# Eight units of the first projection taken by quarters of their rows, in two sets of four, beside the modulation blocks; the rows' norm summed and applied earlier and in pieces

## The chip, the cores and the metric

The kernel runs on one core of a Trainium2 chip. The metric is the device time of one execution in microseconds (us). Engines are written as in the profile: PE is TensorE (PEld its weight loads), DVE is VectorE, ACT is ScalarE, POOL is GpSimd, SP is SyncE; SPq and ACTq are the DMA issues of SP and ACT. "Granted clock" is TensorE's clock as a share of its full speed.

## The reference, cut to what matters

The program is one step of a decoder layer for 288 tokens (256 of a prompt, 32 of eight samples), width 2048. What the change touches is its first part:

```python
mod = silu(c) @ w_ada + b_ada                    # six parts of 2048: sh1, sc1, g1, sh2, sc2, g2
h = rmsnorm(x, norm1_g) * (1 + sc1) + sh1        # needs the first two parts of mod
z = h @ w_in                                     # 2048 -> 3072: u_lru, u_gate, u_pool
...                                              # conv + gated recurrence on u_lru, pooling on u_pool, gate on u_gate
x = x + g1 * (mixed @ w_out)
h2 = rmsnorm(x, norm2_g) * (1 + sc2) + sh2
x = x + g2 * peer(h2)                            # a sum over 16384 experts, by far the longest part
```

All is float32 to the accuracy of the reference; the kernel splits each factor of a product into a high and a low part and adds three products (high by high, high by low, low by high).

## The kernel before, in words

**Units.** Weights come as a stream of 1 MB pieces of 128 partitions x 2048 numbers, called units. The list `FRONT` (line 53) holds the units up to the query projection, in PE's order. A `blk` unit (m, b, k) carries rows 512k to 512k+511 of one 512-wide column block b of the modulation part m (scale is 1, shift is 0); four of them make one block, and there are eight blocks, 32 units, at the head of the list. An `ada` unit carries one 128-row piece of a later part of the modulation. A `z` unit n carries 128 output columns of `w_in` over all 2048 rows; an `o` unit the same of `w_out`, a `q` unit of the query projection. The first eight z units give u_pool, the next eight u_lru, the last eight u_gate.

**Work of a unit.** `blk` and `ada` units are "plain": PE reads them as they land, eight matmul records of 32 columns by 512. After four `blk` units (`block_unit`) ACT copies the sums out (`rows`, line 1190), PE folds them (`fold_rows`, line 1551), and DVE adds the bias (`mod_block`, line 663). A z unit is split first: ACT writes its high part `w_hi` (`hi`, line 1169), DVE the rest `w_lo` (`lo`, line 602), two slots each. PE then makes 16 + 16 products with the high part and 16 with the low part into one PSUM bank (`project`, lines 1482, 1483, 1488), and DVE copies the bank out.

**Activations.** The normalised rows are made in four quarters of 512 of the 2048 model columns: DVE scales and shifts a quarter (`prompt_rows`, `sample_rows`, lines 623, 618, 619), ACT makes its high part (`high_quarter`, line 1203), DVE its low part (`rows_low`, line 630), which raises the semaphore `alo_ready`. Quarter q needs blocks 2q and 2q+1. The sum of squares is one matmul (`sums`, line 1494) behind the eleventh `blk` unit, from which ACT takes the root (`stats`, line 1182), DVE the inverse (line 634), and then multiplies all of x by it in one instruction (line 674).

**Before the blocks are done**, only z units 0 and 1 are begun: their weights have places of their own (`own_raw`), and three of their four quarters are put between the last `blk` units (`quarter_part`, lines 1561, 1562, 1568); the fourth follows behind the blocks.

**Transfers.** SP issues all units in the order of `ISSUES`, each behind a wait for its place. Split units and `blk` units go round a ring of four places, `raw`; the place of a plain unit is free when PE has done it, that of a split unit when DVE has written its low part. `ada` units up to the o units use two places in `x`, which is not needed in that stretch (`AUX`; issue at line 497). The loop over the front on SP is lines 490 to 522.

**Behind the blocks** PE takes z units with one or two `ada` units between them, and beside them the products of the pooling branch and of the recurrence (lines 1597, 1606, 1607, 1501), then the o units, the q units and the experts. DVE's and ACT's loops over the same units hold their other work at unit numbers that are counted from the z units' places (`POOL_AT`, `CONV_AT`, `LRU_AT` and others).

## Time and profile before

| | us |
|---|---|
| median of 3 runs | 2300.39 |
| their range | 2298.23 to 2301.57 |
| the profiled execution | 2297.98 |
| its span, first to last instruction | 2296.2 |

In the profile a line of instructions gives start, length, engine, line and operation, what is written and read, the shapes and the count; in brackets the idle time of the engine before it and what ended it. Matmul records are pipelined, so the sum of single lengths is more than the busy time. PE is busy for 97% of the span; the exceptions lie at the very start, up to about 124 us, and around 350 and 455 us.

### The profile page before, as it was taken

What the parts mean: (1) busy time and instruction counts of PE and PEld (TensorE: products, weight loads), DVE (VectorE), ACT (ScalarE), POOL (GpSimd) and SP (SyncE); (2) the same over time, 40 slices, a digit from 0 to 9 for tenths busy, and PEclk for the clock granted to TensorE, in tenths of its full rate; (3) what the DMA queues carried; (4) which work ended last, traced back from release to release, by engine and by line L of the source; (5) the groups of instructions that cost most, each with busy time, mean ns of one, the idle gap of its engine ahead of it and who ended that gap; (6) DMA issues with size and microseconds to landing.
All of it is one profiled execution on the core that took longest, in us unless ns stands there. A gap on an engine that the chain in (4) does not pass through costs nothing.

```text
span 2296.2 us, 39200 instructions
## 1 busy us (share of the span) xinstructions
PE 2227.5 (97%) x16895; PEld 2108.0 (92%) x16895; DVE 1461.4 (64%) x1986; ACT 849.4 (37%) x768; POOL 18.3 (1%) x60
## 2 busy tenths in 40 slices
PE   5899999999999999999999999999999999999997
PEld 1378788799999999999999999999999999999996
DVE  4236685643788877899994334466566666665668
ACT  1132442332334333554544333333333333333333
POOL 0000000000000000000000000000000000000000
PEclk8799999999999999999999999999999999999998
DMA  9987668766345554666566556665566555555542
GB/s 374 393 334 319 254 256 332 291 240 258 136 168 201 195 183 173 210 237 221 199 222 223 189 204 224 239 207 207 204 222 229 207 206 206 206 206 205 207 163 81
DMA packets 118284, 518.42 MB, mean 226 GB/s; under 512 B 8464, under 2 KB 45712, under 8 KB 62864
## 3 DMA queue, kind: packets, MB, share of 16 engines
q1 hardware_dynamic: 72048, 432.71, 52.0%
q10 hardware_dynamic: 45968, 82.17, 9.9%
q8 instruction: 97, 1.59, 0.3%
q0 software_dynamic: 144, 1.73, 0.2%
q14 instruction: 27, 0.22, 0.0%
HBM read 474.28 MB, written 41.99 MB: 225 GB/s over the span
## 4 chain that ended last, share of the span: by engine, by line
PE 91%; DMA 5%; DVE 3%; ACTq 1%; ACT 1%; issue 0%; DVEq 0%; SPq 0%
PE ps L1482 15%; PE ps L1483 15%; PE ps L1488 15%; PE ps L1741 11%; PE ps L1749 11%; PE ps L1742 11%; DMA raw<-in_w_stream_dram 4%; PE ps L1521 2%; PE ps L1712 2%; PE ps L1561 2%; PE ps L1562 2%; PE ps L1568 2%; DMA x<-in_w_stream_dram 1%; PE ps L1542 1%; DVE w_lo L602 1%; PE ps L1688 0%
## 5 line engine op out<-in xcount | busy, mean ns | idle before, releaser
L1482 PE MATMUL ps<-act_hi,w_hi 128*128 128x288 f32 x2624 | 712.5, 299 | 0.8 <-ACT w_hi L1169 0.7
L1483 PE MATMUL ps<-act_lo,w_hi 128*128 128x288 f32 x2624 | 705.9, 296 | 0.0
L602 DVE TENSOR_TENSOR w_lo<-raw,w_hi 128x2048 fp32r<-128x2048 f32 x196 | 448.5, 2288 | 301.5 <-ACT w_hi L1169 289.7
L1741 PE MATMUL ps<-gw_hi,w_hi 128*128 128x288 f32 x2048 | 548.2, 296 | 1.9 <-ACT w_hi L1169 1.9
L1742 PE MATMUL ps<-gw_lo,w_hi 128*128 128x288 f32 x2048 | 547.6, 296 | 0.0
L1482 PEld LDWEIGHTS ps<-act_hi,w_hi 128*128 128x128 f32 x2624 | 493.6, 188 | 20.2 <-issue 19.8
L1169 ACT ACTIVATE w_hi<-raw 128x2048 fp32r<-128x2048 f32 x212 | 405.6, 1914 | 255.6 <-DMA raw<-in_w_stream_dram 117.4
L1483 PEld LDWEIGHTS ps<-act_lo,w_hi 128*128 128x128 f32 x2624 | 493.4, 188 | 0.3
L1741 PEld LDWEIGHTS ps<-gw_hi,w_hi 128*128 128x128 f32 x2048 | 386.9, 189 | 2.1 <-ACT w_hi L1169 2.1
L1742 PEld LDWEIGHTS ps<-gw_lo,w_hi 128*128 128x128 f32 x2048 | 386.3, 189 | 0.0
L1488 PE MATMUL ps<-act_hi,w_lo 128*128 128x288 f32 x2624 | 374.7, 295 | 0.0
L1488 PEld LDWEIGHTS ps<-act_hi,w_lo 128*128 128x128 f32 x2624 | 356.9, 188 | 0.1
L1749 PE MATMUL ps<-gw_hi,w_lo 128*128 128x288 f32 x2048 | 294.0, 296 | 0.0
L1116 DVE TENSOR_TENSOR acc<-acc,ps 128x288 f32<-128x288 f32 x240 | 108.9, 454 | 279.6 <-PE ps L1749 279.3
L1749 PEld LDWEIGHTS ps<-gw_hi,w_lo 128*128 128x128 f32 x2048 | 279.8, 188 | 0.0
L609 DVE TENSOR_TENSOR w_lo<-raw,w_hi 128x2048 fp32r<-128x2048 f32 x112 | 255.9, 2285 | 4.6 <-DVE acc L1116 4.3
L1352 ACT ACTIVATE acc<-ps 128x288 f32<-128x288 f32 x128 | 52.5, 411 | 482.2 <-PE ps L1488 482.2
L1177 ACT ACTIVATE w_hi<-raw 128x2048 fp32r<-128x2048 f32 x96 | 184.0, 1917 | 81.3 <-PE ps L1742 80.1
L1384 ACT ACTIVATE gw_hi<-prod 128x288 fp32r<-128x288 f32 x128 | 55.6, 444 | 384.4 <-DVE prod L1068 374.8
L1034 DVE TENSOR_TENSOR mix<-mix,csil 128x1024 bf16<-128x1024 bf16 x108 | 125.8, 1220 | 1.2
L1542 PE MATMUL ps<-raw,csil 128*32 128x512 f32 x256 | 50.2, 878 | 30.9 <-DMA raw<-in_w_stream_dram 30.9
L1367 ACT ACTIVATE mix<-ps 128x512 f32<-128x512 f32 x72 | 71.2, 1097 | 2.5 <-PE ps L1712 2.0
(195 smaller groups left out, 1399.4 us busy)
## 6 DMA issues: line engine op xcount, KB each, us to landing
raw<-in_w_stream_dram SPq DMA_DIRECT2D x372, 1024.0 KB, 4.9
x<-in_w_stream_dram SPq DMA_DIRECT2D x32, 1024.0 KB, 7.8
gelus<-acc ACTq DMA_DIRECT2D x16, 1152.0 KB, 5.7
gates_dense<-mix ACTq DMA_DIRECT2D x18, 1024.0 KB, 8.0
gates_in<-gates_dense ACTq DMA_DIRECT2D x16, 1152.0 KB, 8.6
act_hi<-gelus ACTq DMA_DIRECT2D x15, 1152.0 KB, 13.1
mix<-in_w_stream_dram SPq DMA_DIRECT2D x4, 1024.0 KB, 8.3
x<-in_x_dram ACTq DMA_DIRECT2D x1, 2304.0 KB, 12.1
```

The source lines that it names most:

```text
L602: V.tensor_tensor(w_lo[:, s, :], raw_of(u), w_hi[:, s, :].bitcast(F), ALU.subtract).then_inc(lo_ready, 1)
L609: V.tensor_tensor(w_lo[:, s, :], raw_of(n), w_hi[:, s, :].bitcast(F), ALU.subtract).then_inc(lo_ready, 1)
L1034: n = V.tensor_tensor(one2[:, s, j * BT:(j + 1) * BT], hot, parts[:, j, BT * i:BT * i + BT].unsqueeze(2).to_broadcast([P, BT, P]), ALU.mult)
L1116: n = V.tensor_tensor(acc[:, c, :], acc[:, c, :], bank(2 + c % 4, T), ALU.add)
L1169: nc.scalar.activation(w_hi[:, s, :], raw_of(u), ACT.Copy).then_inc(hi_ready, 1)
L1177: nc.scalar.activation(w_hi[:, place(n) % SPL, :], raw_of(n), ACT.Copy).then_inc(hi_ready, 1)
L1482: mm(bank(b, T), w_hi[:, s, w], act_hi[:, c, :], start=c == 0, stop=False)
L1483: n = mm(bank(b, T), w_hi[:, s, w], act_lo[:, c, :], start=False, stop=False)
L1488: n = mm(bank(b, T), w_lo[:, s, w], act_hi[:, c, :], start=False, stop=c == DC - 1)
L1741: mm(bank(2 + b, T), w_hi[:, s, w], gw_hi[:, par, e, :], start=e == 0, stop=False)
L1742: n = mm(bank(2 + b, T), w_hi[:, s, w], gw_lo[:, par, e, :], start=False, stop=False)
L1749: n = mm(bank(2 + b, T), w_lo[:, s, w], gw_hi[:, par, e, :], start=False, stop=e == EG - 1)
```

## The change

- The order of the front is new. Behind the third of the eight blocks and each later one stands one unit `("zq", g, q)`: quarter q of the rows of four z units, set g being z units 4g to 4g+3. Six of the eight `zq` units lie among the `blk` units, the last two behind three `ada` units; z units 8 to 23 follow. Behind each of z units 8 to 17 stand two `ada` units, behind 18 to 22 one. One `ada` unit that stood ahead of the o units now stands among the q units.
- A `zq` unit is one 1 MB transfer into the ring `raw`, in pieces of 2 KB as a `blk` unit's (`quarters_of`). ACT and DVE split it as any other unit. PE makes 48 products into four PSUM banks, 12 for each z unit (`four_quarters`), under waits for the quarter's `alo_ready` and for the banks.
- After each of the first six `zq` units DVE copies or adds the four banks to a sum in SBUF, `zpart` (`keep_part`, 24 instructions); after the last two it adds bank and `zpart` into `pcat` (16 instructions, where 16 copies stood).
- z units 0 and 1 lose their places of their own, and `quarter_part` its use in the front.
- The sum of squares goes behind the seventh `blk` unit (from the eleventh), and the multiplication by the inverse norm is four instructions in place of one.
- The load of the pooling weights on ACT and the three small ACT operations of `soft_exponents` move to other places behind the blocks.

```diff
 _ada = [("ada", m, k) for m in range(2, 6) for k in range(DC)]
-FRONT = [("blk", m, b, k) for b in range(4) for m in (1, 0) for k in range(4)]
+FRONT = []
+for _b in range(4):
+    for _g in range(2):
+        FRONT += [("blk", 1 - _g, _b, k) for k in range(4)]
+        if _b:
+            FRONT.append(("zq", _g, _b - 1))
...
-_then(3)
-_then(2, ("z", 0), ("z", 1))
-for _n in range(2, NZ):
-    _then(1 + _n % 2 if 2 < _n < 20 else 0, ("z", _n))
+_then(2)
+_then(1, ("zq", 0, 3))
+_then(2, ("zq", 1, 3))
+for _n in range(8, NZ):
+    _then((2 if _n < 18 else 1) if _n < 23 else 0, ("z", _n))
 _then(2)
...
 M0 = len(FRONT)
-_z, _out, _q = ([FRONT.index((k, n)) for n in range(m)] for k, m in (("z", NZ), ("o", DC), ("q", DC)))
-SPECIAL = (_z[0], _z[1], _q[0], _q[1])
+BLK = [u for u in range(M0) if FRONT[u][0] == "blk"]
+ZQ = [u for u in range(M0) if FRONT[u][0] == "zq"]
+_out, _q = ([FRONT.index((k, n)) for n in range(DC)] for k in ("o", "q"))
+_z = 4 * ZQ[6:7] + 4 * ZQ[7:] + [FRONT.index(("z", n)) for n in range(8, NZ)]
+SPECIAL = (_q[0], _q[1])
 ZP = NZ + 2 * DC
...
-AUX = [u for u in range(2 * DC + 1, _out[0]) if plain(u)]
+AUX = [u for u in range(BLK[-1] + 1, _out[0]) if plain(u)]
+FIRST = BLK[-1] + 1
 XRAW = 2
...
-    if u in _z[2:]:
+    if u in _z[10:]:
         return _z[_z.index(u) - 2] - 0.5
+    if u in (ZQ[6], ZQ[7], _z[8], _z[9]):
+        return {ZQ[6]: ZQ[5] + 0.5, ZQ[7]: ZQ[6] - 0.5, _z[8]: ZQ[7] - 0.5, _z[9]: ZQ[7] + 0.5}[u]
     return {_out[0]: _z[22] - 0.5, _out[1]: _z[23] - 0.5}.get(u, u)
...
         modrow = view(carve(512), 512)
-        own_raw = {_z[0]: view(ra_o, 2048), _z[1]: view(ra_o + 2048, 2048), _q[0]: view(wts_o, 2048), _q[1]: view(gate_o, 2048)}
+        zpart = view(ra_o, 8, T)
+        own_raw = {_q[0]: view(wts_o, 2048), _q[1]: view(gate_o, 2048)}
...
                 sp.dma_start(own_raw[u], w_stream[row(u)]).then_inc(own_in[u], 16)
+            def quarters_of(u, r, q):
+                sp.dma_start(raw[:, slot(u), :].rearrange("p (k n) -> p k n", n=512),
+                             w_stream[r:r + 4, :, 512 * q:512 * q + 512].rearrange("k p n -> p k n")
+                             ).then_inc(raw_in[slot(u)], 16)
...
                         sp.wait_ge(lo_ready, lows(old))
-                if u == 24:
-                    own(_z[0])
-                    own(_z[1])
                 if u == _out[2]:
...
                 if k[0] == "blk":
-                    r = ORDER.index(("ada", k[1], 4 * k[3]))
-                    sp.dma_start(raw[:, slot(u), :].rearrange("p (k n) -> p k n", n=512),
-                                 w_stream[r:r + 4, :, 512 * k[2]:512 * k[2] + 512].rearrange("k p n -> p k n")
-                                 ).then_inc(raw_in[slot(u)], 16)
+                    quarters_of(u, ORDER.index(("ada", k[1], 4 * k[3])), k[2])
+                elif k[0] == "zq":
+                    quarters_of(u, ORDER.index(("z", 4 * k[1])), k[2])
                 else:
...
             mod_block(1)
+            def keep_part(g, q):
+                i = 2 * q + g
+                dve.wait_ge(pe_unit, ZQ[i] + 1)
+                if q:
+                    dve.wait_ge(zpart_ready, 4 * (i - 1))
+                for n in range(4):
+                    p = zpart[:, 4 * g + n, :]
+                    if q:
+                        V.tensor_tensor(p, p, bank(n, T), ALU.add).then_inc(zpart_ready, 1)
+                    else:
+                        V.tensor_copy(p, bank(n, T)).then_inc(zpart_ready, 1)
             inv_std(1, rstd[:, 0, :])
-            link(V.tensor_tensor(work2, x[:, :, :], rstd[:, 0, :].unsqueeze(1).to_broadcast([P, DC, T]), ALU.mult))
+            for q in range(NQ):
+                c = quarter_of(q)
+                ch.done(V.tensor_tensor(work2[:, c, :], x[:, c, :], rstd[:, 0, :].unsqueeze(1).to_broadcast([P, DC // NQ, T]), ALU.mult))
+            ch.wait()
             for q in range(NQ):
                 if q:
                     mod_block(2 * q)
+                    lo(ZQ[2 * q - 2])
+                    keep_part(0, q - 1)
                     mod_block(2 * q + 1)
...
                 sample_rows(q, work2, scale1, mod[:, 0])
+                if q:
+                    lo(ZQ[2 * q - 1])
                 rows_low(q, work2, 0)
-                if q == 2:
-                    lo(_z[0])
-                    lo(_z[1])
+                if 0 < q < NQ - 1:
+                    keep_part(1, q - 1)
             dve.wait_ge(alo_ready, L1)
...
             at_unit(LAST + 1, lambda: lo(_out[1]))
-            for u in range(2 * DC, _out[0]):
+            for u in range(BLK[-1] + 1, _out[0]):
                 kind = FRONT[u - 1]
-                if kind[0] == "z" and kind[1] < 16:
+                if kind[0] == "zq" and kind[2] < NQ - 1:
+                    keep_part(kind[1], kind[2])
+                elif kind[0] == "zq":
+                    dve.wait_ge(pe_unit, u)
+                    dve.wait_ge(zpart_ready, 8 * (NQ - 1))
+                    for n in range(4 * kind[1], 4 * kind[1] + 4):
+                        V.tensor_tensor(pcat[:, n, HIST:PAT], zpart[:, n, 0:SEQ], bank(n % 4, SEQ), ALU.add)
+                        V.tensor_tensor(by_seq(pcat, PAT, PS)[:, n, :, HIST:], zpart[:, n, SEQ:T].rearrange("p (b t) -> p b t", t=NS),
+                                        bank(n % 4, NB * NS, SEQ).rearrange("p (b t) -> p b t", t=NS), ALU.add).then_inc(bank_free[n % 2], 1)
+                elif kind[0] == "z" and kind[1] < 16:
                     n = kind[1]
-                    dst, start, step = (pcat, PAT, PS) if n < 8 else (ucat, CAT, CS)
                     dve.wait_ge(pe_unit, u)
-                    V.tensor_copy(dst[:, n % 8, step - NS:step - NS + SEQ], bank(n % 2, SEQ))
-                    V.tensor_copy(dst[:, n % 8, start:start + NB * step].rearrange("p (b k) -> p b k", k=step)[:, :, step - NS:],
+                    V.tensor_copy(ucat[:, n % 8, CW - 1:CAT], bank(n % 2, SEQ))
+                    V.tensor_copy(by_seq(ucat, CAT, CS)[:, n % 8, :, CW - 1:],
                                   bank(n % 2, NB * NS, SEQ).rearrange("p (b t) -> p b t", t=NS)).then_inc(bank_free[n % 2], 1)
...
                     f()
-                if not plain(u) and u != _z[0]:
+                if not plain(u):
                     lo(next_split(u))
...
             def block_rows(j):
-                act.wait_ge(pe_unit, 4 * j + 4)
+                act.wait_ge(pe_unit, BLK[4 * j + 3] + 1)
                 rows(j)
...
             act.dma_start(hist, hist_d).then_inc(in_hist, 16)
-            block_rows(2)
             high_quarter(0, 0)
-            block_rows(3)
-            high_quarter(1, 0)
-            block_rows(4)
-            block_rows(5)
-            high_quarter(2, 0)
-            hi(_z[0])
-            hi(_z[1])
-            block_rows(6)
-            block_rows(7)
-            high_quarter(3, 0)
+            for q in range(1, NQ):
+                block_rows(2 * q)
+                hi(ZQ[2 * q - 2])
+                block_rows(2 * q + 1)
+                hi(ZQ[2 * q - 1])
+                high_quarter(q, 0)
...
             at_unit(_z[20] + 1, gate_gelu)
-            at_unit(_z[3], soft_exponents)
-            for u in range(2 * DC, _out[0]):
-                if not plain(u) and u != _z[0]:
+            at_unit(_z[9], soft_exponents)
+            for u in range(BLK[-1] + 1, _out[0]):
+                if not plain(u):
                     hi(next_split(u))
...
                     hi(_out[1])
-                if u == _z[7]:
+                if u == _z[8]:
                     act.dma_start(poolw, poolw_d).then_inc(in_poolw, 16)
...
+            def four_quarters(u, g, q):
+                s, i = place(u) % SPL, 2 * q + g
+                pe.wait_ge(std_ready, 1)
+                pe.wait_ge(alo_ready, q + 1)
+                pe.wait_ge(hi_ready, place(u) + 1)
+                cut = [(n, c, slice(512 * n + P * c, 512 * n + P * c + P)) for n in range(4) for c in range(4)]
+                for n, c, w in cut:
+                    if c == 0 and i == 7:
+                        pe.wait_ge(bank_free[n % 2], n // 2 + 1)
+                    elif c == 0 and i:
+                        pe.wait_ge(zpart_ready, 4 * (i - 1) + n + 1)
+                    mm(bank(n, T), w_hi[:, s, w], act_hi[:, 4 * q + c, :], start=c == 0, stop=False)
+                    m = mm(bank(n, T), w_hi[:, s, w], act_lo[:, 4 * q + c, :], start=False, stop=False)
+                m.then_inc(pe_hi, 1)
+                pe.wait_ge(lo_ready, lows(u))
+                for n, c, w in cut:
+                    m = mm(bank(n, T), w_lo[:, s, w], act_hi[:, 4 * q + c, :], start=False, stop=c == 3)
+                m.then_inc(pe_unit, 1)
             pe.wait_ge(fold_ready, 1)
-            for u in range(2 * DC):
-                block_unit(u, u // 4, u % 4)
-                if u == 10:
+            for u in range(BLK[-1] + 1):
+                if u in ZQ:
+                    four_quarters(u, *FRONT[u][1:])
+                    continue
+                j, k = divmod(BLK.index(u), 4)
+                block_unit(u, j, k)
+                if BLK.index(u) == 6:
                     sums(1, rstd[:, 1, :], 2)
-                if u % 4 == 3:
-                    fold_rows(u // 4)
-                if 25 <= u < 31:
-                    quarter_part(_z[u % 2 ^ 1], u % 2 ^ 1, (u - 25) // 2, 0)
+                if k == 3:
+                    fold_rows(j)
...
                 extra[LRU_AT[c]] = extra.get(LRU_AT[c], []) + [lambda c=c: lru_mm_of(c)]
-            for u in range(2 * DC, _out[0]):
+            for u in range(BLK[-1] + 1, _out[0]):
                 kind = FRONT[u]
...
                     ada_unit(u, kind[1], kind[2])
-                elif kind[1] < 2:
-                    quarter_part(u, kind[1], 3, 0)
+                elif kind[0] == "zq":
+                    four_quarters(u, *kind[1:])
                 else:
...
                     project(u, place(u), kind[1] % 2)
...
```

## Rows read from the trace of the kernel before

**Rows 1.** The page: parts 1 and 2.

```profile
span 2296.2 us, 39200 instructions
PE 2227.5 (97%) x16895; PEld 2108.0 (92%) x16895; DVE 1461.4 (64%) x1986; ACT 849.4 (37%) x768; POOL 18.3 (1%) x60
...
PEclk8799999999999999999999999999999999999998
DMA  9987668766345554666566556665566555555542
```

**Rows 2.** Busy time by stage, us; PEclk is the granted clock.

```profile
core 0: us, PE busy (x) PEld busy (x) DVE busy (x) ACT busy (x) POOL busy (x), PEclk, DMA share, GB/s
44.00:92.40 48.40, 34.09 (x164) 11.86 (x156) 22.54 (x33) 9.80 (x10) 0.00 (x0) 0.61 1.05 391
92.40:113.67 21.27, 19.84 (x150) 11.60 (x148) 2.64 (x10) 1.62 (x3) 0.00 (x0) 1.00 1.03 395
113.67:115.94 2.27, 0.00 (x1) 0.03 (x1) 1.36 (x1) 0.73 (x1) 0.02 (x1) 1.00 0.92 357
115.94:119.40 3.46, 3.46 (x14) 3.46 (x15) 0.13 (x1) 1.11 (x1) 3.21 (x18) 0.51 0.95 369
...
124.10:317.80 193.70, 191.15 (x1356) 160.33 (x1354) 123.85 (x175) 73.64 (x63) 3.64 (x5) 1.00 0.75 295
...
350.00:2296.20 1946.20, 1921.92 (x14877) 1889.46 (x14877) 1273.79 (x1719) 746.13 (x675) 9.93 (x27) 0.99 0.59 208
```

**Rows 3.** PE in order of time, among the blocks.

```profile
46.76 1.06 PE L1542 MATMUL ps<-raw,csil 128*32 128x512 f32 x8
50.17 1.08 PE L1542 MATMUL ps<-raw,csil 128*32 128x512 f32 x8 [2.34 <-DMA raw<-in_w_stream_dram]
...
66.43 1.06 PE L1542 MATMUL ps<-raw,csil 128*32 128x512 f32 x8 [1.17 <-DMA raw<-in_w_stream_dram]
...
97.03 1.08 PE L1551 MATMUL ps<-fold,mix 128*128 128x32 f32 x8 [0.72 <-ACT mix L1190]
```

**Rows 4.** The chain that ended last: start, length, what.

```profile
128.59 2.08 PE ps L1488 x16
134.99 2.12 PE ps L1488 x16
137.11 1.85 PE ps L1521 x16
...
315.73 2.11 PE ps L1488 x16
```

**Rows 5.** ACT and DVE in order of time, the norm and the first quarter.

```profile
32.92 1.28 ACT L1182 ACT_TABLE_LOAD   x1
43.83 0.50 ACT L1182 ACTIVATE rstd<-ps,epsc 128x288 f32<-128x288 f32 x1 [9.62 <-PE ps L1494]
...
54.54 1.36 DVE L630 TENSOR_TENSOR act_lo<-mix,act_hi 128x1152 fp32r<-128x1152 f32 x1 [1.23 <-ACT act_hi L1203]
```

**Rows 6.** Groups by line, 124 to 318 us, and one of the page.

```profile
L602 DVE TENSOR_TENSOR w_lo<-raw,w_hi 128x2048 fp32r<-128x2048 f32 x22 | 50.2, 2284 | 7.1 <-ACT w_hi L1169 4.5 <-issue 2.4
L1169 ACT ACTIVATE w_hi<-raw 128x2048 fp32r<-128x2048 f32 x22 | 42.1, 1913 | 55.0 <-PE ps L1483 51.5 <-issue 3.5
...
L1116 DVE TENSOR_TENSOR acc<-acc,ps 128x288 f32<-128x288 f32 x240 | 108.9, 454 | 279.6 <-PE ps L1749 279.3
```

**Rows 7.** Single transfers at 0.7, 100.9, 138.2, 138.5 and 139.0 us; last column issue to landing.

```profile
raw<-in_w_stream_dram SPq DMA_DIRECT2D x1, 1024.0 KB, 5.4
raw<-in_w_stream_dram SPq DMA_DIRECT2D x1, 1024.0 KB, 6.3
x<-in_w_stream_dram SPq DMA_DIRECT2D x1, 1024.0 KB, 4.7
raw<-in_w_stream_dram SPq DMA_DIRECT2D x1, 1024.0 KB, 8.3
x<-in_w_stream_dram SPq DMA_DIRECT2D x1, 1024.0 KB, 10.3
```

**Rows 8.** SP's issues in order of time.

```profile
138.17 0.33 SPq L497 DMA_DIRECT2D x<-in_w_stream_dram  x1
138.54 0.43 SPq L522 DMA_DIRECT2D raw<-in_w_stream_dram  x1
139.03 7.92 SPq L497 DMA_DIRECT2D x<-in_w_stream_dram  x2
```

**Rows 9.** Waits between 123 and 340 us: total, times, longest.

```profile
PE ps L1521 <- DMA x<-in_w_stream_dram: 3.2, 4, 1.2
```

More of the change, by code:

```diff
@@ L415, in hybrid_step @@
         csil_ready = sem("csil_ready")
+        zpart_ready = sem("zpart_ready")
         sq_ready, stat_ready, std_ready = sem("sq_ready"), sem("stat_ready"), sem("std_ready")
```

## The prediction

> **What bounds the kernel now.** I read the page first: PE is busy for 2227.5 us of 2296.2 [rows 1], so time can come only from PE's idle or slow stretches. Its clock line shows the weak place: the first two of the 40 slices. Next the table by stage [rows 2]. From 350 us on PE is busy 1921.9 of 1946.2 us at full clock: nothing there depends on the front but its start. From 124.1 to 317.8, the z units, PE is busy 191.15 of 193.7, while the transfers run at 295 GB/s: this stretch is PE's. From 44 to 92.4 it is the other way round: the DMA share is over 1, 391 GB/s, and PE has 34.1 us of work in 48.4 at a granted clock of 0.61. There the blocks' weights set the pace. In order of time [rows 3], PE waits for nearly each `blk` unit; the units at 50.17 and 66.43 are the 14th and 20th of the stream, so one takes 16.26/6 = 2.71 us to come, and PE needs 1.0 of it at full clock. PE has room, and the change puts 4.5 more z units' worth of products into it (six `zq` units against 1.5 z units).
>
> **The sum is made by two points:** X, where PE has done the sixth `zq` unit, and what remains from there to the end of the last z unit, which is now at 315.73 + 2.11 = 317.84 [rows 4].
>
> **What remains.** A z unit takes 6.44 us: low products end at 130.67 and 137.11, with one z unit between [rows 4]. A `zq` unit has the same 48 products. Two `ada` units take 1.85 [rows 4], so 0.95 is taken for one. From 124.1 the old order has 22 z and 26 `ada` units to the end of the last z, in 193.7 us; the new order has from X 16 z, 2 `zq` and 30 `ada`. So 193.7 - 4 x 6.44 + 4 x 0.95 = 171.7 us, pooling and recurrence unchanged in it.
>
> **X.** The first `zq` is the 13th transfer. The 13th `blk` runs at 46.76 and the next lands at 50.17 with the history's load ahead of it; that load moves forward with the norm, so I place the landing at 50.17 - 2.71 = 47.5. ACT's high part takes 1.91 [rows 6]: start 49.6. From then on a cycle repeats: one `zq`, four `blk`, a fold. The ring has four places, and the next `zq` goes into the place of the first `blk` *behind* the present `zq`. PE takes in order, so that `blk` cannot be read until the `zq` is done. Hence: `zq`, one `blk` (1.0), issue to landing, high part (1.91), next `zq`. The three other `blk` and the fold (0.72 wait and 1.08, [rows 3]) lie beside the transfer.
> - Issue to landing is not shown for a lone transfer in 2 KB pieces. A lone one in long pieces took 4.7, the first of the kernel 5.4, one behind a queue 6.3 [rows 7]. The queue is empty here, and followers are issued 1 us apart: I take 5.1, near the first two, and keep 4.7 and 6.3.
> - PE then idles some 2.4 us ahead of each `zq`, behind a wait of 0.7 and a fold. In the trace 2.27 us without a matmul were followed by 3.46 us at 0.51, the lower of the two levels (1.2 GHz), though PE was never idle in them [rows 2]: a loss of 3.46 x 0.49 = 1.70 us. I take it in each of the six, 0 and twice that as bounds. `zq` = 8.14.
> - Four hand-overs between engines: 0.3 by the gaps in the rows' times, an estimate.
>
> The cycle is 8.14 + 1.0 + 5.1 + 1.91 + 0.3 = 16.45 us, against 5 x 2.71 = 13.55 for the transfers alone: the ring, not the rate, would bound. X = 49.6 + 5 x 16.45 + 8.14 = 140.0, and the last z ends at 140.0 + 171.7 = 311.7, which is 6.1 us earlier.
>
> The Trainium skill ("DMA: Bandwidth & Descriptors", Anatomy of one DMA) gives a transfer 2.0 us fixed plus its bytes at 436 GB/s, an estimate of 4.4 us for 1 MB; the sum would be 5 x 0.7 = 3.5 us earlier by it. The rows are longer, 4.7 at least.
>
> **What is added and hidden.**
> - *Norm.* ACT's root cannot come before the copy of block 1 and its table load end at 32.92 + 1.28 = 34.2, against 43.83; from there to the first low quarter it is 54.54 + 1.36 - 43.83 = 12.1 [rows 5], so `alo_ready` is at 46.3, ahead of the 49.6 at which the weights are split. Without the move it would be 55.9, 6 us late for the first `zq`. Four multiplications for one cost three starts of DVE, inside those 3 us.
> - *`keep_part`.* 24 instructions of about 0.45 us by the accumulation of a 288-column bank [rows 6], 1.8 a unit. Among the blocks the banks are wanted again only 8 us later; behind them two `ada` units (1.85) lie between, and the first bank needs 0.45. DVE is busy under half of that stretch [rows 2]. Uncovered it would be 0.45 for each of six, 2.7. The last 16 additions replace copies of the same size.
> - *DVE's `lo` and ACT's `hi`* of six units move forward (2.28 and 1.91 each [rows 6]). `lo` of the second set stands behind the fold, the scaling and the shift, ends about 7 us after the fourth `blk`, and PE wants it 4.3 + 1.7 us after the `zq` starts: not late.
> - *SP and POOL.* The ring's waits are those counted in X; POOL's history copies wait for the last low quarter, which comes some 7 us behind the last `blk` (140.0 - 16.45 + 4 = 127.6), near 135; the pooling sums that need them start behind the eighth `zq`, 2 x 6.44 and three `ada` behind X, near 156.
> - *Pairs of `ada` units.* Each z of 8 to 17 now has two beside it, in two places of `x`. Issued as the last pair is done, a pair and a ring unit queue as at 138.17, 138.54 and 139.03 [rows 8], and these landed at 142.9, 146.8 and 149.3. The second of a pair is wanted 1.85 + 6.44 = 8.3 us after the first issue; the middle one landed 8.7 after. That is a late 0.4 in the pairs with no pooling or recurrence product beside them, and the pooling weights now load together with the pooling state's store. PE waits 3.2 us for `x` today [rows 9]; I add 1.0, with 0 and 5.6 (two bare pairs by 11.2 - 8.3 each) as ends.
> - *One `ada` unit* moves behind the o units, where PE is the bound: 1.0.
>
> **Sum.** 6.1 - 1.0 - 1.0 = 4.1 us less: 2293.9 for an execution like the profiled one (2297.98). That one lies 2.4 below the median of the runs, 2300.39; against the median I forecast 2296.3.
>
> **Rivals.**
> - *A, the clock holds and the ring turns faster.* With no loss of clock and 4.7 to land, the cycle is 6.44 + 1.0 + 4.7 + 1.91 + 0.3 = 14.35, X = 49.6 + 71.75 + 6.44 = 127.8, the last z ends at 299.5: 18.3 less 2.0, so 16.3 earlier, 2284. For it: PE would be busy some 80% of a cycle, and the clock held from 92.4 to 113.67 at 93% [rows 2]. Against: the fall after 2.27 idle us.
>   The Trainium skill ("TensorE: Matmul & The Clock Gate", What's actually happening) makes the lower clock the state of an engine that has been idle, so that a gap with a fold in it would not lower it; by that rule A is the time. The trace disagrees with so mild a reading: it fell after 2.27 us.
> - *B, PE itself becomes the bound of the front (slower).* From 44 to 92.4 PE was 70% busy and had 0.61 of the clock [rows 2]. If each `zq` runs at half clock for twice as long, its loss is 3.4, the cycle 18.15, X = 49.6 + 90.75 + 9.84 = 150.2, the last z at 321.9: 4.1 + 2.0 = 6.1 later, 2306.5. It decides from a cycle of 17.1 us on: there 41.3 + 6 x 17.1 + 171.7 (X written in cycles) comes within 2.0 of 317.84. Against: within a `zq` nothing makes PE pause.
> - *C, the gain is given back behind the blocks.* With the pairs of `ada` units at their far end (5.6 for 1.0) 4.6 us are lost again and the time stays: 2300.9. For it: the landings of 139.03. Against: pooling and recurrence products fill eight of the ten pairs.
>
> **How the numbers follow.** What a measurement here can tell from no change is 0.2%, 4.6 us. Forecast 0.45, its own range 2291 to 2301 (loss of clock 1.2 to 2.2, landing 4.9 to 5.5); it lies at the edge, 0.20 faster and 0.25 same. A 0.25, faster. B 0.18, slower but for 0.01. C 0.12, 0.10 same and 0.02 slower. Together faster 0.45, same 0.36, slower 0.19. The range goes a little past A's 2284, to 2283, and to B's 2306.
>
> **What would show it.** Right: `zq` units start every 16 to 17 us with 2 us of idle PE before each, the first 3 us of each at the lower clock, the DMA share below 1 in each cycle, the sixth `zq` ending near 140 and the last z near 312, `x` waits of 4 us behind. Wrong: a cycle near 14 with the clock at 1.00 (A), over 17 (B), long waits of L1521 for `x` (C), PE waiting in `four_quarters` for `zpart` or `alo_ready` (a cover I took as whole), or time moved elsewhere than before 318 us.

## The result and the profile after

The changed kernel takes 2309.29 us (median of 5, 2308.4 to 2310.2) against 2300.66 for the kernel before (5 runs on the same chip): a ratio of 1.0038, interval 1.0026 to 1.0049. It is 8.6 us slower, where 4.1 us faster was forecast, and lies outside the range. The profiled execution took 2308.40 us, its span is 2306.6.

The page of the changed kernel, parts 1 and 2, as [rows 1]:

```profile
span 2306.6 us, 39230 instructions
PE 2224.9 (96%) x16895; PEld 2117.8 (92%) x16895; DVE 1471.1 (64%) x2013; ACT 848.7 (37%) x768; POOL 18.2 (1%) x60
...
PEclk8889999999999999999999999999999999999998
DMA  9897777767345554666566556665556655555542
```

PE is busy for 2.6 us less (it was 2227.5) in a span that is 10.4 longer, so it is idle for 13.0 us more. Busy time does not tell the whole, since products at the lower clock count as busy too. The clock line shows where: three weak slices at the head instead of two. The changed kernel by stage, with columns as in [rows 2]:

```profile
core 0: us, PE busy (x) PEld busy (x) DVE busy (x) ACT busy (x) POOL busy (x), PEclk, DMA share, GB/s
44.00:124.00 80.00, 63.50 (x397) 49.87 (x395) 27.76 (x49) 15.81 (x13) 0.00 (x0) 0.76 0.86 311
44.00:144.40 100.40, 80.10 (x511) 63.35 (x512) 37.23 (x63) 21.17 (x17) 5.10 (x18) 0.78 0.84 309
144.40:190.00 45.60, 39.81 (x281) 31.05 (x282) 31.55 (x53) 12.66 (x10) 0.70 (x1) 0.93 0.88 350
190.00:235.00 45.00, 43.59 (x284) 33.74 (x283) 21.84 (x43) 9.93 (x7) 0.00 (x0) 1.00 0.73 291
...
280.00:315.00 35.00, 32.37 (x240) 28.30 (x239) 23.28 (x19) 23.67 (x17) 0.44 (x2) 1.00 0.85 329
...
360.00:2306.00 1946.00, 1920.02 (x14885) 1888.06 (x14885) 1274.00 (x1719) 745.67 (x676) 9.94 (x27) 1.00 0.59 209
```

Three stretches have most of the idle or slow PE: up to 144.4 (44 to 124 is also given by itself, for comparisons below), from there to 190, and 280 to 315. The long rest is as it was. The chain that ended last, in the changed kernel (start, length, what), gives the start of the first `zq` unit, one cycle of the front, then the end of the sixth `zq` unit, then that of the last z unit:

```profile
49.53 0.58 PE ps L1630
...
58.56 1.04 PE ps L1580 x8
59.62 5.13 DMA raw<-in_w_stream_dram
64.77 1.92 ACT w_hi L1212
66.69 0.25 issue
66.94 0.58 PE ps L1630
...
75.81 1.04 PE ps L1580 x8
...
144.38 1.85 PE ps L1559 x16
...
324.87 2.11 PE ps L1526 x16
```

One `blk` unit on PE frees the place (1.04), the transfer takes 5.13 from its issue, ACT splits it in 1.92, and the next `zq` starts at 66.94 and ends at 75.81. The six `zq` units take 9.03, 8.87, 8.80, 8.80, 8.79 and 8.69 in this chain, 8.83 in the mean. X is 144.38 and the last z ends at 326.98 (317.84 before [rows 4]). PE in order of time in that cycle; in brackets the idle time before:

```profile
58.49 3.64 PE L1580 MATMUL ps<-raw,csil 128*32 128x512 f32 x32
62.85 1.08 PE L1589 MATMUL ps<-fold,mix 128*128 128x32 f32 x8 [0.72 <-ACT mix L1233]
66.94 0.58 PE L1630 MATMUL ps<-act_hi,w_hi 128*128 128x288 f32 x1 [3.01 <-ACT w_hi L1212]
67.31 0.44 PE L1631 MATMUL ps<-act_lo,w_hi 128*128 128x288 f32 x1
67.55 0.44 PE L1630 MATMUL ps<-act_hi,w_hi 128*128 128x288 f32 x1
```

Products that start 0.24 us apart are at the lower of the two levels (1.2 GHz); at full clock they are 0.13 to 0.14 apart. Each of the six `zq` begins so.

Behind X, PE waits as follows in the changed kernel (total, times, longest):

```profile
PE ps L1559 <- DMA x<-in_w_stream_dram: 5.7, 2, 2.9
PE ps L1520 <- ACT w_hi L1212: 2.6, 1, 2.6
PE ps L1539 <- ACT mix L1295: 1.4, 1, 1.4
PE ps L1666 <- ACT mix L1274: 0.8, 1, 0.8
```

PE in order of time, the same kernel, at the second wait for `x`:

```profile
175.88 1.94 PE L1559 MATMUL ps<-x,csil 128*32 128x512 f32 x8 [2.89 <-DMA x<-in_w_stream_dram]
```

That `ada` unit takes 1.94 instead of 0.99 to 1.07: the granted clock is 0.50 from here to about 181. In the same stretch of the kernel before, 124.1 to 317.8, the only wait was 2.1 us for `x`:

```profile
PE ps L1521 <- DMA x<-in_w_stream_dram: 2.1, 3, 1.1
```

### The profile page after: what moved, and what is told of

Same layout as the page of the kernel before. It is cut to its first block, busy times and chain, and to the rows that moved or that the text cites. A ratio compares the mean times of both kernels' runs of the same rounds, so it can differ in the third digit from the quotient of the medians.

```text
span 2306.6 us, 39230 instructions
## 1 busy us (share of the span) xinstructions
PE 2224.9 (96%) x16895; PEld 2117.8 (92%) x16895; DVE 1471.1 (64%) x2013; ACT 848.7 (37%) x768; POOL 18.2 (1%) x60
## 4 chain that ended last, share of the span: by engine, by line
PE 89%; DMA 4%; DVE 4%; ACT 2%; ACTq 1%; issue 1%; SPq 0%; DVEq 0%
PE ps L1520 14%; PE ps L1521 14%; PE ps L1526 14%; PE ps L1801 11%; PE ps L1809 11%; PE ps L1802 11%; DMA raw<-in_w_stream_dram 3%; PE ps L1772 2%; PE ps L1559 2%; PE ps L1599 2%; PE ps L1606 1%; PE ps L1600 1%; PE ps L1630 1%; PE ps L1631 1%; ACT w_hi L1212 1%; DMA x<-in_w_stream_dram 1%
## 5 line engine op out<-in xcount | busy, mean ns | idle before, releaser
L1520 PE MATMUL ps<-act_hi,w_hi 128*128 128x288 f32 x2528 | 688.5, 299 | 3.4 <-ACT w_hi L1212 3.4
L1521 PE MATMUL ps<-act_lo,w_hi 128*128 128x288 f32 x2528 | 682.1, 297 | 0.0
L1520 PEld LDWEIGHTS ps<-act_hi,w_hi 128*128 128x128 f32 x2528 | 476.6, 189 | 22.0 <-issue 20.8
L1521 PEld LDWEIGHTS ps<-act_lo,w_hi 128*128 128x128 f32 x2528 | 476.5, 188 | 0.3
L1526 PE MATMUL ps<-act_hi,w_lo 128*128 128x288 f32 x2528 | 359.6, 295 | 0.0
L1526 PEld LDWEIGHTS ps<-act_hi,w_lo 128*128 128x128 f32 x2528 | 343.4, 188 | 0.0
L1077 DVE TENSOR_TENSOR mix<-mix,csil 128x1024 bf16<-128x1024 bf16 x108 | 125.8, 1220 | 1.2
L1630 PE MATMUL ps<-act_hi,w_hi 128*128 128x288 f32 x128 | 46.0, 374 | 15.2 <-ACT w_hi L1212 15.2
```

Source lines behind the costliest of these rows:

```text
L1077: n = V.tensor_tensor(one2[:, s, j * BT:(j + 1) * BT], hot, parts[:, j, BT * i:BT * i + BT].unsqueeze(2).to_broadcast([P, BT, P]), ALU.mult)
L1520: mm(bank(b, T), w_hi[:, s, w], act_hi[:, c, :], start=c == 0, stop=False)
L1521: n = mm(bank(b, T), w_hi[:, s, w], act_lo[:, c, :], start=False, stop=False)
L1526: n = mm(bank(b, T), w_lo[:, s, w], act_hi[:, c, :], start=False, stop=c == DC - 1)
```

## The experiments

Each edit is made to the changed kernel. Letters in the expectations: R, the ring sets the cycle of the front; K, the lower clock in the `zq` units is what made it long; S, transfers behind the blocks are what PE waits for; G, among them the pooling weights are at fault. "Before" is the first kernel, run on the same chip. The runs were made in three groups, each on a chip of its own: the first four edits (before: 2301.11), the next four (2302.36) and the last three (2301.25). Each ratio is to the before of its group; differences of microseconds between groups, and to the 2309.29 of the change, are good to one or two us.

**A place of its own for the `zq` weights.** The transfer then waits only for the low part of the `zq` unit before.

```diff
+        zraw = view(ra_o + 8 * T, 2048)
...
-                if rank(u) >= RAW:
+                if u in ZQ:
+                    if u != ZQ[0]:
+                        sp.wait_ge(lo_ready, lows(ZQ[ZQ.index(u) - 1]))
+                elif rank(u) >= RAW:
```

> The weights of all eight zq units go to a place of their own, so that the next zq unit's transfer no longer waits for the blk unit behind the present one. Theory R (the ring of four, read in PE's order, sets the cycle of 17.2 us): the cycle falls to what the transfers alone need, 5 x 2.71 = 13.6 us, the idle time ahead of each zq unit from 3.0 us to 1.5 or less, the sixth zq unit ends near 49.5 + 5 x 13.6 + 8 = 125 us instead of 144.4, and the kernel gains 15 to 20 us on the changed one (some 2290 us). Rival P (PE at the lower clock sets it): the cycle stays above 16.5 us and the time within 4 us of 2309.

Measured: 2304.70, ratio 1.0015 (1.0006 to 1.0024), 4.6 us better than the change. PE in order of time in this kernel (in the numbering of its lines, L1639 is a `zq` product, L1568 an `ada` unit):

```profile
79.89 0.58 PE L1639 MATMUL ps<-act_hi,w_hi 128*128 128x288 f32 x1 [0.92 <-ACT w_hi L1221]
94.29 0.37 PE L1639 MATMUL ps<-act_hi,w_hi 128*128 128x288 f32 x1 [0.93 <-ACT w_hi L1221]
...
132.95 1.93 PE L1568 MATMUL ps<-x,csil 128*32 128x512 f32 x8 [4.20 <-DMA x<-in_w_stream_dram]
...
165.54 1.93 PE L1568 MATMUL ps<-x,csil 128*32 128x512 f32 x8 [3.53 <-DMA x<-in_w_stream_dram]
```

`zq` units start 13.4 to 15.6 us apart, 14.4 in the middle, and X is 128.7, 15.7 earlier. So the ring did set the cycle. A part of the gain is the clock, since the gaps are shorter: the five `zq` units behind the first take 6.6 to 8.1 us. But some two thirds were given back behind X, and the gain of 15 to 20 us that was expected did not come: the `x` waits are 9.8 us, four in number, and each of these `ada` units runs at half clock. The first comes because SP issues the next two `ada` transfers only at 125.8, behind the seventh `zq`, whose place must first be free.

**The pooling weights loaded earlier**, among the blocks, away from the pooling state's store.

```diff
-                if u == _z[8]:
-                    act.dma_start(poolw, poolw_d).then_inc(in_poolw, 16)
...
+                if q == 1:
+                    act.dma_start(poolw, poolw_d).then_inc(in_poolw, 16)
```

> Only the load of the pooling weights is moved, from behind the eighth zq unit to about 70 us, where the transfers have idle time. Theory G (two loads and a store collide with the pairs of ada units at 158 to 178 us): the two waits for x of 2.83 and 2.89 us fall to 2 us or less in all, the clock stays at 1.00 there, and 3 to 6 us are gained (2303 to 2306 us). Rival Q (two places in x are too few for two ada units to each z unit, whatever else is in flight): the waits stay over 4 us in all and the time within 2 us of 2309.

Measured: 2310.58, 1.0036 (1.0022 to 1.005): no gain. PE in order of time in this kernel shows one long wait where two were:

```profile
162.57 1.06 PE L1559 MATMUL ps<-x,csil 128*32 128x512 f32 x8 [0.18 <-DMA x<-in_w_stream_dram]
175.72 1.94 PE L1559 MATMUL ps<-x,csil 128*32 128x512 f32 x8 [4.50 <-DMA x<-in_w_stream_dram]
```

4.7 us in place of 5.7. The pooling weights are not the cause; the pair of `ada` transfers and the pool state's store are still there together.

**The gap in front of each `zq` filled** with 20 products that nobody reads.

```diff
                     fold_rows(j)
+                    for _ in range(20 if j > 2 else 0):
+                        mm(bank(4 + j % 2, T), act_hi[:, 0, 0:P], act_hi[:, 0, :], start=True, stop=True)
```

> 20 matmuls whose result nothing reads are added on PE behind each fold from the fourth block on, in the 3.0 us of idle time ahead of a zq unit. Theory K (the idle time costs the clock as well, 2.4 us in each zq unit): the five zq units behind them take 6.4 to 6.9 us instead of 8.9, the sixth ends 10 to 12 us earlier (near 133 us), the kernel gains 8 to 12 us (2297 to 2301). Rival: the clock falls for another reason, or the dummies only delay the zq units; the time stays within 3 us of 2309 or is longer.

Measured: 2300.67, 1.0000 (0.9991 to 1.0009): 8.6 us gained by adding work. PE in this kernel, in order of time:

```profile
63.59 2.88 PE L1650 MATMUL ps<-act_hi 128*128 128x288 f32 x20
66.78 0.37 PE L1630 MATMUL ps<-act_hi,w_hi 128*128 128x288 f32 x1 [0.30 <-ACT w_hi L1212]
66.99 0.29 PE L1631 MATMUL ps<-act_lo,w_hi 128*128 128x288 f32 x1
```

Its row by stage, columns as above, and from its chain the end of the sixth `zq` unit:

```profile
44.00:124.00 80.00, 72.54 (x532) 54.86 (x529) 29.55 (x54) 16.47 (x14) 0.00 (x0) 0.93 0.93 334
```

```profile
134.10 1.85 PE ps L1559 x16
```

The clock of that stretch is 0.93, where the change has 0.76. The five `zq` units behind the added products start at full clock and take 6.5 to 6.6 us, the cycle there is 15.0 to 15.4 and X is 134.1. (The profiled execution, 2297.97, is the fastest of the eleven.) The `x` waits behind are 5.7 as before. So the lower clock is a cause of its own, and comes from the idle PE ahead of the `zq`, not from the `zq`'s own products.

**The gate's function later on ScalarE**, by one z unit.

```diff
-            at_unit(_z[20] + 1, gate_gelu)
+            at_unit(_z[21], gate_gelu)
```

> Only the place of the gate's GELU in ScalarE's order is moved, behind the split of z unit 22 (it stands ahead of it in the changed kernel, behind it in the kernel before). Theory: PE's wait of 2.63 us for w_hi at 312.8 us is ScalarE's order alone; it goes, and the last z unit ends 2 to 3 us earlier, 2306 to 2307 us. Rival: the chain of scans and gate sets the end of that stretch anyway, and nothing is gained.

Measured: 2305.91, 1.0022 (1.0013 to 1.0031), 3.4 better than the change; the wait of 2.6 at 312.76 is gone. It stood there because ACT's split of a z unit's weights came, in ACT's order, behind the gate's function, and that behind a wait for the scans.

**The pairs of `ada` units two z units later.**

```diff
-    _then((2 if _n < 18 else 1) if _n < 23 else 0, ("z", _n))
+    _then((2 if 9 < _n < 20 else 1) if _n < 23 else 0, ("z", _n))
```

> Only the spread of the ada units behind the blocks is changed: two each behind z units 10 to 19 in place of 8 to 17, one behind the others up to 22. Theory S (the pair of ada units beside z unit 8 is late because it is issued together with the store of the pooling state, and two places in x leave no slack): PE's two waits for x, 5.7 us at 172 to 178, fall under 1.5 us, the clock stays at 1.00 behind them, and 5 to 9 us are gained on the changed kernel (2300 to 2304 us). Rival: the transfers are late by their sum, the wait only moves to the next pair, and the time stays within 2 us of 2309.

Measured: 2304.63, 1.0009 (1.0000 to 1.0019). The last z ends at 319.3, 7.7 earlier, and the clock from 144 to 190 stays at 1.00; 3.8 of it are lost again behind the z units. Waits of PE in this kernel:

```profile
PE ps L1559 <- DMA x<-in_w_stream_dram: 4.0, 3, 3.2
```

The wait shrank less than expected. Most of the gain is the clock and the 2.6 us on ScalarE, which went as well, though the gate's function stands where it did: with the units spread anew the scans come earlier, and ACT is through with the gate at 301.5 (310.8 in the change). So that wait needs both ACT's order and late scans. The pooling state's store has not been moved in any run, so how much of the waits is its doing, and how much that of the two places, is open.

**Own place, a new order of issue, late pairs and late gate together.** Only the order of issue is shown here; the other edits are those above.

```diff
-        return {ZQ[6]: ZQ[5] + 0.5, ZQ[7]: ZQ[6] - 0.5, _z[8]: ZQ[7] - 0.5, _z[9]: ZQ[7] + 0.5}[u]
+        return {ZQ[6]: ZQ[6], ZQ[7]: ZQ[7], _z[8]: ZQ[6] + 0.2, _z[9]: ZQ[7] - 0.5}[u]
```

> The own place of e1_own_place with three more edits: SP issues the two ada units behind the sixth zq unit ahead of the seventh zq unit (they were queued behind its wait for VectorE), the ada units are spread as in e5_pairs_later, and the GELU stands as in e4_gelu_later. Theory (ring, queue order and pairs are the causes, and they add): the sixth zq unit ends near 130 us, no wait for x over 1 us follows, the last z unit ends at 303 to 306 us, 12 to 15 us ahead of the kernel before, and the time is 2287 to 2291 us. Rival (behind the blocks the transfers are the bound, so what the front gains is lost there): the last z unit ends at 312 us or later, 2296 us or more.

Measured: 2294.97, 0.9967 (0.9956 to 0.9979): faster than the kernel before, but 4 us above the 2291 that was expected at most. The profiled execution is the slowest of the seven, 2300.57; its last z ends at 314.0, not at 303 to 306. A new wait stands ahead of the last two `zq` units, PE in order of time:

```profile
136.72 0.58 PE L1639 MATMUL ps<-act_hi,w_hi 128*128 128x288 f32 x1 [3.77 <-DVE mix L707]
149.63 0.37 PE L1639 MATMUL ps<-act_hi,w_hi 128*128 128x288 f32 x1 [3.91 <-DVE mix L916]
```

DVE adds the banks only behind its low part of the next `zq` weights, and with one place these weights land late.

**The filled gap, late pairs and late gate together**, the ring kept. The edits are those above.

> The ring of the changed kernel is kept; the matmuls of e3_fill_gap, the spread of e5_pairs_later and the place of e4_gelu_later are put together. If the three losses are independent, their gains add: the sixth zq unit ends near 134 us, the last z unit near 307 us, 2291 to 2295 us. If the clock's loss and the waits for x are one and the same cause (an early PE waits longer for the same transfers), the time is no better than e3_fill_gap's 2301 by more than 3 us.

Measured: 2287.97, 0.994 (0.9926 to 0.9954): 21 us better than the change, faster than the kernel before, and 3 us under the 2291 to 2295 that was expected. Rows by stage of this kernel (its profiled execution took 2290.03):

```profile
44.00:124.00 80.00, 72.64 (x535) 54.68 (x531) 29.02 (x52) 16.54 (x14) 0.00 (x0) 0.94 0.92 336
124.00:190.00 66.00, 64.57 (x463) 54.23 (x466) 45.64 (x74) 21.39 (x15) 5.80 (x19) 1.00 0.90 361
```

From its chain, the pieces at the end of the sixth `zq` and of the last z unit:

```profile
133.89 1.85 PE ps L1559 x16
...
303.86 2.13 PE ps L1526 x16
```

X is 133.9, and the last z ends 172.1 us behind it: near the 171.7 that the prediction had for this stretch, with 1.4 us of waits for `x` left.

**`keep_part` made twice as long.** A copy of each bank into space not yet used goes ahead of each of the 24 instructions.

```diff
                     p = zpart[:, 4 * g + n, :]
+                    w = 4 * i + n
+                    V.tensor_copy(view(xc_o, DC, T)[:, w % DC, :] if w < DC else view(ii_o, 8, T)[:, w - DC, :], bank(n, T))
```

> In the changed kernel VectorE copies each PSUM bank once more, to a place that nothing reads, ahead of each of the 24 instructions that keep the parts: its work for them is doubled (some 1.8 us more for each of six zq units). Theory (the parts on VectorE's side are hidden): the cycle stays 17.2 us and the time within 1.5 us of 2309. Rival (VectorE's parts hold PE up at the banks): the cycle or the stretch at the seventh zq unit grows, 4 to 11 us longer.

Measured: 2309.20, 1.0031 (1.002 to 1.0041): no change in the time, as forecast, and PE waits nowhere for the parts. The cycle was not the same, though. In this execution `zq` units start 16.2 to 17.2 us apart and X is 142.3, 2.1 earlier. The third of them, in order of time and as a row by stage:

```profile
82.98 0.37 PE L1632 MATMUL ps<-act_hi,w_hi 128*128 128x288 f32 x1 [3.10 <-ACT w_hi L1214]
```

```profile
82.98:91.07 8.09, 8.09 (x48) 7.92 (x48) 2.12 (x1) 0.00 (x0) 0.00 (x0) 0.79 1.03 377
```

Behind an idle time of 3.1 us it takes 8.09 at a clock of 0.79; the same unit of the change takes 8.73 at 0.72. So what such a gap costs differs between executions; that the doubled copies have to do with it is not shown.

**The norm's sum put back** behind the eleventh `blk` unit.

```diff
-                if BLK.index(u) == 6:
+                if BLK.index(u) == 10:
                     sums(1, rstd[:, 1, :], 2)
```

> The changed kernel with the sum of squares put back behind the eleventh blk unit; the four multiplications and all else stay. The prediction's step says that the move brings the first low quarter from 55.9 to 46.3 us, so without it the first zq unit should start near 56 in place of 49.5 and the sixth end near 150 in place of 144.4; the time rises by at most these 6 us, to 2312 to 2315 (ratio about 1.005 to 1.0065), less what the waits for x behind the blocks, which come from transfers and not from PE, give back. If the move is worth nothing, the first zq unit still starts near 50 and the time stays at 2309 (1.0038).

Measured: 2318.83, 1.0075 (1.006 to 1.0089): 9.5 us slower than the change (8.5 by the ratios), more than the 6 expected. PE in order of time in this kernel:

```profile
55.28 1.92 PE L1589 MATMUL ps<-fold,mix 128*128 128x32 f32 x8 [9.73 <-ACT mix L1233]
57.17 0.58 PE L1630 MATMUL ps<-act_hi,w_hi 128*128 128x288 f32 x1
```

The first `zq` starts 7.6 us later than in the change. PE waits 9.73 us for ACT's copy of the block, since ACT stands first at the root of the norm, then at the first quarter; I had counted only the low quarter. X is 151.9, 7.5 later. The rest comes behind it: 1.5 up to the last z, where the same wait of 2.6 us for ACT is followed by 3 us at the lower clock (0.50 from 322 to 324; in the change the clock stays at 1.00 behind it), and 1.4 behind the z units.

**Own place for the first six `zq` alone**, the last two through the ring, with late pairs and late gate. The edit is shown against the own place above.

```diff
-            if u in ZQ:
+            if u in ZQ[:6]:
                 return zraw
```

> The changed kernel with a place of their own for the weights of the first six zq units alone; the seventh and eighth go through the ring, whose last places are free by then; the late pairs of ada units and the later gate. Theory: the two waits of 3.9 and 3.8 us that PE had for the banks ahead of the seventh and eighth zq, where all eight shared the one place, came from the late landing of their weights, and go; the sixth zq ends near 129, the last z near 307 (314.0 before), the time is near 2288 (2286 to 2291, ratio 0.993 to 0.995). Rival: the three transfers that are then issued together land as late as before, and PE waits for x by as much as it gained: last z near 314, time near 2295 (0.997).

Measured: 2291.32, 0.9956 (0.9941 to 0.997). The profiled execution is the fastest of the five, 2286.81: the waits ahead of the last two `zq` units are gone, X is 129.4 and the last z ends at 305.5. One long wait for `x` came back, in PE's order of time:

```profile
157.99 1.07 PE L1568 MATMUL ps<-x,csil 128*32 128x512 f32 x8 [3.33 <-DMA x<-in_w_stream_dram]
```

The median is some 3 us above the 2288 that was expected; the theory on the weights' landing holds, the rival is right for that wait.

**The same with six unread products behind each fold.**

```diff
+                    for _ in range(6 if j > 2 else 0):
+                        mm(bank(4 + j % 2, T), act_hi[:, 0, 0:P], act_hi[:, 0, :], start=True, stop=True)
```

> The kernel of the run before with six unread products of 128 columns behind each fold from the fourth on, some 0.8 us at full clock. Theory: what is left in front is the clock, lowered by the 0.9 to 1.4 us without work and the fold ahead of each zq; the fill takes away most of it, the clock between 44 and 124 rises from 0.84 to 0.93 or more, and the time falls by 2 to 4 us against the run before, to 2284 to 2288 (ratio 0.992 to 0.9935). Rival: from here on the transfers among the blocks set the pace (2.71 us each, a cycle of 13.55); then the cycle stays near 14.4 and the time equal to the run before within 1 us.

Measured: 2286.22, 0.9936 (0.992 to 0.9952), the fastest here, though its interval overlaps with that of the run before and with that of the filled ring. Rows by stage of this kernel:

```profile
44.00:124.00 80.00, 71.30 (x527) 53.73 (x524) 35.47 (x63) 21.43 (x17) 0.71 (x3) 0.94 1.03 382
314.00:329.00 15.00, 14.22 (x93) 12.30 (x93) 7.81 (x19) 2.59 (x2) 0.00 (x0) 0.89 0.49 190
```

From its chain, the end of the last z unit:

```profile
297.02 2.13 PE ps L1535 x16
```

X is 125.7: the DMA share is over 1 now, the transfers move 382 GB/s beside the 391 of the kernel before [rows 2], and `zq` units start 13.5 to 14.4 us apart, so in front the transfers are close to being the bound. The last z ends at 299.15, 6.8 earlier than in the filled ring, but this execution is only 4.5 shorter than that one (2285.48 against 2290.03): 2.3 are lost again behind the z units. The clock of 0.89 there is 1.7 us by estimate; where the rest went is open.

## Why the prediction was wrong, step by step

The forecast for an execution like the profiled one was -4.1; it is 2308.40 - 2297.98 = +10.4. The 14.5 between them are 4.4 up to X (144.4 for 140.0), 9.9 from X to the last z (182.6 for 171.7 + 1.0), and 0.3 behind it (1979.6 for 1978.4 + 1.0).

**X: the mechanism was right, the clock term too small.** The cycle is blk 1.04, transfer 5.13, ACT 1.92, hand-overs 0.29, against 1.0, 5.1, 1.91 and 0.3: these sum to 0.07 too little, 0.3 in five cycles. The `zq` itself takes 8.83 in the mean, not 8.14: over the 6.44 of full clock a loss of 2.39 in place of 1.70. Six times that difference is 4.1, nearly all of the 4.4. This is the term of the front that was mis-sized. The price had been taken from the one stretch that the trace before showed, 3.46 us at 0.51 behind one idle piece of 2.27 [rows 2]; here the lower level lasts about 5 us behind two idle pieces, 0.72 and 3.01, with a fold between (2.4 had been reckoned for the second). The cycle of 17.2 is past the 17.1 from which rival B decides. B had doubled the loss and named PE as the bound; the fill shows that it is the clock, since adding products takes the loss away. The other way out of the cycle, a place of its own, is shown too. The price is not a fixed one: in the run with `keep_part` doubled the second and third `zq` lost 1.6 us or so behind the same gaps.

The estimate of 4.4 us for a transfer that the prediction worked out from the Trainium skill ("DMA: Bandwidth & Descriptors", Anatomy of one DMA) rests on a fit that the section gives for transfers issued by GpSimd. Those of SP took 5.02 to 5.21 here, near the 5.1 that the sum used.

The Trainium skill ("TensorE: Matmul & The Clock Gate", What's actually happening) says that the throttled clock is the default and that activity releases it. The trace agrees: the unread products alone raised the clock from 44 to 124 us from 0.76 to 0.93. The mild reading that gave rival A its time, that a fold in the gap would keep the clock, does not hold behind these gaps.

**From X to the last z: the step that failed most.** Four terms exceed the forecast.
- Pairs of `ada` units: 5.7 us of waits against 2.1 in the same stretch before, so 3.6 where 1.0 was taken: 2.6 too little. The bound of 5.6 held. Issue to landing was 10.4 and 13.2 us for the pair issued from 161.49 on, and 15.3 for the ring's unit at 162.99, beside 12.4 for the pooling state's store; the rows I had were 8.3 and 10.3 [rows 7].
- The clock that falls behind these waits: 5.3 us at 0.50, so 2.6. I had priced waits there by their length alone.
- ScalarE's order: 2.6. No such wait stood in the old order, and I did not follow ACT's queue past the blocks. The run with the later gate shows it.
- PE's waits for ACT's squares in the pooling and for its sigmoid in the recurrence, 1.4 and 0.8; neither was in the forecast. The 1.4 stands in the faster kernels too; no run took it away.

They sum to 10.0, for the 9.9. That the rest of the reckoning was sound is borne out by the filled ring, where X to the last z is 172.1.

**What was right.** The first `zq` starts at 49.53 (49.6 forecast); the ring and not the rate sets the cycle; `keep_part` shows no cost, even doubled; one `ada` unit behind the o units costs about its 1 us (1.3 more behind the z units, other moves of that stretch included). The norm's move is needed, and was worth 8.5 to 9.5 and not the 6 that I gave it: X moves by 7.5, because ACT's order makes PE wait for a copy, not just for the low quarter.

**Rival C**, the gain given back behind the blocks, was the nearest for that stretch, but it came on top of a front that had already lost 4.4 of its 6.1.

## What to carry to other kernels

Where work is put into an engine's gaps, price the gaps that remain: in the changed kernel each left the engine at half clock well into the next piece of work, more than the gap looked worth, and products that nobody reads gave 8.6 us back. Look for the unit whose place in a ring comes free only behind the unit in work: here the next `zq` could not be fetched while the present one ran, and a place of its own took the cycle from 17.2 to 14.4 us. An earlier end of one stage is a gain only if the transfers and the other engines' queues of the next one come earlier too: follow SP's and ACT's order past the point where the change ends.

## What the runs showed of the hardware

- A 1 MB transfer in pieces of 2 KB that was issued into an empty queue, with the next ones behind it about 1 us apart, took 5.02 to 5.21 us from issue to landing in the five cycles of the changed kernel; the five that were under way together near 160 us (two of `ada`, a ring unit, the pooling weights and the pool state's store) took 9.4 to 15.3.
- The same idle time can be followed by either level of the clock. With own places, a fold and then 0.92 and 0.93 us idle stood ahead of the `zq` units at 79.89 and 94.29; the first took 8.04 us at a clock of 0.80, the second 6.56 at full clock. Behind the wait of 2.6 us for ACT late in the z units the clock stayed at 1.00 in the change and fell to 0.50 with the norm's sum put back. A gap's length alone did not tell which. Rows by stage, own places:

```profile
79.89:87.93 8.04, 8.04 (x48) 7.87 (x49) 2.12 (x1) 0.00 (x0) 0.00 (x0) 0.80 1.05 388
94.29:100.85 6.56, 6.56 (x49) 6.40 (x49) 4.69 (x7) 1.17 (x1) 0.00 (x0) 1.00 1.05 388
```
